# A decoder layer in three token groups instead of two, with eight places for the weight stream of the first group

### Which function is being tuned?

```python
proj = x @ w_in
ua, va, q, k, v, r, gk_low, g_a, g_b = split(proj)
va_n = layernorm(gelu(va))
y_a = chunk_spatial_gate(gelu(ua), va_n, w_s, b_s)        # chunks of 128 positions
log_a = log_sigmoid(gk_low @ w_gk + b_gk) / TAU
o, S_new = gla(q * DK**-0.5, k, v, log_a, S0)             # recurrent over the tokens
y_b = silu(r) * rms_norm(o)
m = sigmoid(g_a) * (y_a @ w_br_a) + sigmoid(g_b) * (y_b @ w_br_b)
x1 = layernorm(ALPHA * x + m @ w_o)
# product-key experts: 8 heads, 16 of 128*128 rows for each token and head
idx, gate = choose(x1 @ w_q, keys)
h = gelu(einsum('thkd,td->thk', u_tab[idx], x1))
x2 = layernorm(ALPHA * x1 + einsum('thk,thkd->td', gate * h, v_tab[idx]))
x3 = x2 + (p @ w_pe) * sigmoid(x2 @ w_pg)
```

### Which lines change?

There are three groups: tile 0, tile 1, and tiles 2, 3 with the sample. Each streams all weights, so there are 144 blocks instead of 96. The first group alone runs ahead of the gathers. The second is spread over the slots from step -1, slot 2 to step 5, slot 2, the third from step 5, slot 3 to step 13, slot 6. The blocks held in other buffers and the late half of `bra` are gone; instead the weight stream has eight places up to the first `w_q` block, four of them in the buffers of the v rows, and four places from then on. Two u buffers that were lent for steps 1 to 4 are gone too. Operations on all columns of a group now run on 128 columns in the first two groups (256 before).

```diff
-TILES = ((0, 1), (2, 3, NT))
-NG = (256, 256 + S)
+TILES = ((0,), (1,), (2, 3, NT))
+LAST = len(TILES) - 1
+NG = (128, 128, 256 + S)
+SECOND_BY, THIRD_FROM = (5, 2), (5, 3)
...
+def span(g):
+
+    return local(g) if g < LAST else slice(0, CW)
...
+def single(g):
+
+    q, r, gb = columns(g, "q"), columns(g, "r"), columns(g, "gb")
+    v = [natural(g, "v", i) for i in range(4)]
+    att, o, kv, ot = ([("job", g, name, i, g) for i in range(2)] for name in ("att", "o", "kv", "ot"))
+    out = [("job", g, "low", 0)] if g == 0 else []
+    out += q[:2] + [("job", g, "decay", h) for h in range(H)] + [("soft", g)] + q[2:] + [("scan", g)] + columns(g, "k")
+    out += v[0] + [("decays", g)] + v[1] + v[2] + v[3]
+    out += [att[0], r[0], r[1], o[0], kv[0], r[2], att[1], r[3], r[4], o[1], kv[1], r[5], r[6], ("rms", g), r[7]]
+    gb = gb[4:] + gb[:4]
+    out += gb[:2] + ot + gb[2:] + columns(g, "brb")
+    if g:
+        out += spread_norm("normv", g)
+    for i in range(4):
+        out += natural(g, "va", i)
+    out += weave(columns(g, "ua"), [("vln", g, part) for part in range(2)])
+    out += weave(columns(g, "ga"), [("job", g, "z", half, g) for half in range(2)])
+    return out + (weave(columns(g, "bra"), spread_norm("norm1", g)) if g else columns(g, "bra"))
...
-    first, second, bra1 = choice(0, 0), choice(0, 1), branch(1)
-    out = mixers(0) + wo[0][:2] + [("first stats",)] + wo[0][2:] + x1[0] + [("row copy", 0)] + bra1[:1] + turn(0, "t1", 0) + wq[:1]
...
-    behind = spread_over(wq[3:PH] + turn(0, "t1", 1) + wq[PH:] + mixers(1) + close + wq2[:1], (-1, 7), (13, 6))
-    behind.update(spread_over(wq2[1:], (13, 10), (15, 15)))
+    first, second = choice(0, 0), choice(0, 1)
+    out = mixers(0) + wo[0][:2] + [("first stats",)] + wo[0][2:] + x1[0] + [("row copy", 0), ("job", 1, "low", 0)] + turn(0, "t1", 0)
...
+    behind = spread_over(wq[0][5:] + mixers(1) + wo[1] + x1[1] + turn(1, "t1", 1) + wq[1], (-1, 2), SECOND_BY)
+    for table in (spread_over(mixers(LAST) + close + wq2[:1], THIRD_FROM, (13, 6)), spread_over(wq2[1:], (13, 10), (15, 15))):
+        for at, events in table.items():
+            behind[at] = behind.get(at, []) + events
...
-STREAM = stream_of(0) + stream_of(1)
+STREAM = [b for g in range(len(TILES)) for b in stream_of(g)]
 AT = {b: s for s, b in enumerate(STREAM)}
-HELD = {b: n for n, b in enumerate(HELD_BLOCKS)}
+DEEP = STREAM.index((0, "wq", 0, 0))
+assert DEEP % (2 * RING) == 0
+
+
+def ring_places():
+
+    out, uses, holder = [], {}, {}
+    for s in range(len(STREAM)):
+        slot = s % (2 * RING if s < DEEP else RING)
+        out.append((slot, uses.get(slot, 0), holder.get(slot)))
+        uses[slot], holder[slot] = uses.get(slot, 0) + 1, s
+    return out
...
-EARLY_FROM, EARLY_TO = u_number(1, 3), u_number(5, 0)
-EARLY = [UB + 2, UB + 3]
-U_PLACE = places(UB, u_number(ITERS - 1, TOPK - 1) + 1, {EARLY_FROM: EARLY, U_LATE: [UB, UB + 1]},
-                 {slot: EARLY_TO for slot in EARLY})
+U_PLACE = places(UB, u_number(ITERS - 1, TOPK - 1) + 1, {U_LATE: [UB, UB + 1]})
...
+        ring += [at(O_VBUF + 2048 * i, KC, BC) for i in range(RING)]
+        ring_wide += [at(O_VBUF + 2048 * i, KC // 2, 512) for i in range(RING)]
...
-                if s >= RING:
-                    sp.wait_ge(pj_done, last_job(STREAM[s - RING]) + 1)
+                slot, _, held_by = RING_PLACE[s]
+                if held_by is not None:
+                    sp.wait_ge(pj_done, last_job(STREAM[held_by]) + 1)
...
             load_v_norm()
+            for s in range(RING, 2 * RING):
+                load_block(s)
             for j in range(2):
                 sp.dma_start(x1[:, j, :], x_all[cols(j), :]).then_inc(xr_in[j], 16)
             sp.dma_start(keysT, keys_t).then_inc(keys_in, 16)
...
+                elif slot < VB:
+                    pool.wait_ge(pj_done, last_job(STREAM[DEEP - 1]) + 1)
...
-                        last = mm(out[:, 0:at_cols.stop - at_cols.start], w[:, k, 128 * c:128 * c + 128], src[:, k, at_cols],
+                        last = mm(out[:, 0:ng], w[:, k, 128 * c:128 * c + 128], src[:, k, span(g)],
                                   start=k == 0, stop=k == KC - 1)
```

More of the change, by code:

```diff
@@ L61, in group @@
 def group(j):
-    return 0 if j < 2 else 1
+    return min(j, LAST)
 def rows(j):
@@ L88, in natural @@
     return [("job", g, name, i, j) for j in TILES[g]]
[L91 to L98, removed]
 def weave(a, b):
@@ L109, in weave, with spread_norm @@
     return out
-def spread_norm(name):
-    return [("job", 1, name, i, c) for i in range(2) for c in range(2)]
+def spread_norm(name, g=LAST):
+    return [("job", g, name, i, c) for i in range(2) for c in range(2)]
+def single(g):
[15 more added lines that the diff above has]
+    return out + (weave(columns(g, "bra"), spread_norm("norm1", g)) if g else columns(g, "bra"))
 def mixers(g):
+    if g < LAST:
+        return single(g)
     j0, j1 = TILES[g][:2]
@@ L122, in mixers @@
     v = [natural(g, "v", i) for i in range(4)]
[L123 to L128, removed]
+    out = q + columns(g, "k") + low + [("scaled",)] + v[0] + decay + [("soft", g)] + v[1] + [("scan", g)] + v[2] + [("decays", j0)]
+    out += v[3] + [("decays", j1), ("decays", NT)]
     r = columns(g, "r")
@@ L134, in mixers @@
     gb = gb[4:] + gb[:4]
[L135 to L150, removed]
+    out += ot[j0] + [("job", g, "sk", 0, NT)] + gb[:1] + ot[j1]
+    for h in range(H):
+        out += [("head", h)] + [("job", g, "outer", h, pair) for pair in range(4)] + [("query", h)]
+        out += gb[2 * h + 1:min(2 * h + 2, 7)] + [("job", g, "os", h, NT)] + gb[2 * h + 2:min(2 * h + 3, 7)]
+    va = [natural(g, "va", i) for i in range(4)]
+    out += [("rms", NT)] + gb[7:] + va[0] + ot[NT] + va[1] + va[2] + va[3]
+    out += columns(g, "brb") + spread_norm("normv")
     vln = [("vln", j, part) for j in TILES[g] for part in range(2)]
-    out += weave(ua, vln)
+    out += weave(columns(g, "ua"), vln)
     out += weave(columns(g, "ga"), [("job", g, "z", half, j) for j in TILES[g] for half in range(2)])
-    out += weave(columns(g, "bra"), spread_norm("norm1")) if g else branch(0)
-    return out
+    return out + weave(columns(g, "bra"), spread_norm("norm1"))
 def out_rows(g):
@@ L171, in cost @@
         return 3.5
-    if e[0] == "job" and late(e):
-        return 2.2
+    if e[0] == "job" and e[1] < LAST and e[2] in ("q", "k", "r", "gb", "ua", "ga", "bra", "brb"):
+        return 2.0
     if e[0] == "job":
@@ L197, in rest @@
 def rest(j):
-    return turn(1, "t2", j) + [("job", 1, w, s, j) for s in range(4) for w in ("pg", "pe")]
+    return turn(LAST, "t2", j) + [("job", LAST, w, s, j) for s in range(4) for w in ("pg", "pe")]
 def choice(j, h):
@@ L259, in plan @@
     x1 = [[("x1", j, part) for part in range(2)] for j in range(NT + 1)]
-    wo = [[("job", 0, "wo", i, j) for i in range(4)] for j in TILES[0]]
-    wq = [("job", 0, "wq", i, j) for j in TILES[0] for i in range(PH)]
-    first, second, bra1 = choice(0, 0), choice(0, 1), branch(1)
-    out = mixers(0) + wo[0][:2] + [("first stats",)] + wo[0][2:] + x1[0] + [("row copy", 0)] + bra1[:1] + turn(0, "t1", 0) + wq[:1]
[L264 to L268, removed]
-    behind = spread_over(wq[3:PH] + turn(0, "t1", 1) + wq[PH:] + mixers(1) + close + wq2[:1], (-1, 7), (13, 6))
-    behind.update(spread_over(wq2[1:], (13, 10), (15, 15)))
+    wo = [[("job", j, "wo", i, j) for i in range(4)] for j in range(LAST)]
+    wq = [[("job", j, "wq", i, j) for i in range(PH)] for j in range(LAST)]
+    first, second = choice(0, 0), choice(0, 1)
+    out = mixers(0) + wo[0][:2] + [("first stats",)] + wo[0][2:] + x1[0] + [("row copy", 0), ("job", 1, "low", 0)] + turn(0, "t1", 0)
+    out += wq[0][:1] + first[:2] + wq[0][1:2] + first[2:4] + second[:2] + wq[0][2:3] + first[4:5] + second[2:3] + wq[0][3:4]
+    out += first[5:] + second[3:4] + wq[0][4:5] + second[4:6]
+    close = out_rows(LAST) + [e for j in TILES[LAST] for e in x1[j]]
+    close += [e for j in TILES[LAST] for e in turn(LAST, "t1", j)]
+    wq2 = queries(LAST)
+    behind = spread_over(wq[0][5:] + mixers(1) + wo[1] + x1[1] + turn(1, "t1", 1) + wq[1], (-1, 2), SECOND_BY)
+    for table in (spread_over(mixers(LAST) + close + wq2[:1], THIRD_FROM, (13, 6)), spread_over(wq2[1:], (13, 10), (15, 15))):
+        for at, events in table.items():
+            behind[at] = behind.get(at, []) + events
     behind.setdefault((END, 10), []).append(("order", NT - 1))
@@ L276, in plan @@
         for e in events:
-            if e[:3] == ("job", 1, "wo"):
+            if e[0] == "job" and e[1] and e[2] == "wo":
                 takes.setdefault(divmod(TOPK * n + k + 1, TOPK), []).append(("take", e))
@@ L286, in plan @@
                 behind.setdefault(divmod(TOPK * at[0] + at[1] + 3 + k, TOPK), []).append(("take", e))
-    taken = [[("take", e)] for e in wo[1]] + [[e] for e in x1[1]]
-    for k, events in zip((2, 3, 5, 6, 8, 10), taken):
-        behind[-1, k] = events + behind.get((-1, k), [])
```

(155 more changed lines are left out.)

71 lines of the change are left out of this document (27 added, 44 removed).

### Where does the old version spend its time?

One profiled execution on the slowest core, in us unless ns is written; L12 is line 12 of the kernel. 1 busy time (PEld: TensorE's weight loads), 2 busy tenths in 40 slices (PEclk: granted clock), 3 DMA queues, 4 the chain that ended last, 5 costly groups with the idle time before them and its releaser, 6 DMA issues.

```text
span 1852.2 us, 20994 instructions
## 1 busy us (share of the span) xinstructions
PE 1626.7 (88%) x7330; PEld 938.0 (51%) x7330; DVE 1166.1 (63%) x3034; ACT 427.5 (23%) x861; POOL 1003.0 (54%) x1069
## 2 busy tenths in 40 slices
PE   8999998999888899999996997788776677888797
PEld 7888897876555465656662563123321111141134
DVE  1120226967687764776768665778887858776642
ACT  2330202224442122232211222111322111130122
POOL 0000003655565555655566766667777777776775
PEclk9999999999997799999998999999999999999999
DMA  7335634999999999999999999999999999999997
GB/s 297 137 117 221 230 114 190 369 413 411 395 400 413 414 384 411 412 412 409 411 410 386 380 411 413 408 408 409 408 409 409 409 410 393 409 405 375 408 409 288
DMA packets 173190, 672.22 MB, mean 363 GB/s; under 512 B 20727, under 2 KB 24439, under 8 KB 159262
## 3 DMA queue, kind: packets, MB, share of 16 engines
q0 software_dynamic: 151520, 546.94, 74.7%
q1 hardware_dynamic: 21422, 123.81, 17.2%
q10 hardware_dynamic: 144, 0.13, 0.0%
HBM read 663.40 MB, written 7.41 MB: 362 GB/s over the span
## 4 chain that ended last, share of the span: by engine, by line
PE 45%; DMA 23%; DVE 16%; POOL 9%; issue 5%; ACT 2%; SPq 0%; ACTq 0%; DVEq 0%; POOLq 0%
PE PJ L1762 17%; DMA at<-in_u_tab,idx 12%; DMA at<-in_v_tab,idxV 10%; PE PJ L1635 8%; PE Y L1810 6%; DVE at L1496 6%; PE PJ L1619 5%; POOL at L787 4%; POOL at L769 4%; PE PJ L1646 2%; DVE at L1363 1%; PE PJ L1721 1%; PE PJ L1658 1%; PE PJ L1712 1%; PE PJ L1728 0%
## 5 line engine op out<-in xcount | busy, mean ns | idle before, releaser
L769 POOL DMA_INDIRECT at<-in_u_tab,idx x512 | 484.5, 946 | 557.0 <-DVEq L1381 300.8
L1496 DVE CUSTOM_DVE_ANT_0 at<-at,XD 128x1024 f32<-128x1024 f32 x512 | 615.4, 1215 | 221.1 <-DMA at<-in_u_tab,idx 209.8
L1810 PE MATMUL Y<-at,at 128*32 128x512 f32 x1920 | 563.5, 636 | 126.9 <-DMA at<-in_v_tab,idxV 123.1
L787 POOL DMA_INDIRECT at<-in_v_tab,idxV x512 | 487.7, 953 | 262.6 <-issue 133.9
L1762 PE MATMUL PJ<-at,at 128*128 128x264 f32 (+2 forms) x1920 | 411.7, 373 | 10.3 <-ACT at L947 4.3
L1762 PEld LDWEIGHTS PJ<-at,at 128*128 128x128 f32 x1920 | 344.6, 192 | 83.1 <-issue 21.3
L1810 PEld LDWEIGHTS Y<-at,at 128*32 128x32 f32 x1920 | 118.7, 114 | 508.3 <-DMA at<-in_v_tab,idxV 284.7
L1635 PE MATMUL PJ<-at,at 128*128 128x256 f32 (+2 forms) x960 | 220.6, 388 | 4.8 <-DVE at L1338 2.6
L1635 PEld LDWEIGHTS PJ<-at,at 128*128 128x128 f32 (+2 forms) x960 | 166.7, 177 | 56.4 <-issue 11.9
L1619 PE MATMUL PJ<-at,at 128*128 128x256 f32 (+1 forms) x640 | 142.1, 380 | 0.0
L1619 PEld LDWEIGHTS PJ<-at,at 128*128 128x128 f32 (+1 forms) x640 | 107.2, 170 | 33.2 <-issue 6.6
(11 more groups left out here) (280 smaller groups left out, 1368.8 us busy)
## 6 DMA issues: line engine op xcount, KB each, us to landing
at<-in_w_blk SPq DMA_DIRECT2D x72, 1024.0 KB, 7.9
at<-in_w_q SPq DMA_DIRECT2D x16, 1024.0 KB, 9.0
at<-in_w_o SPq DMA_DIRECT2D x8, 1024.0 KB, 7.5
at<-in_u_tab,idx POOLq DMA_INDIRECT x512, 13.7
at<-in_v_tab,idxV POOLq DMA_INDIRECT x512, 12.1
at<-in_state SPq DMA_DIRECT2D x4, 1024.0 KB, 8.1
out_st_s<-at SPq DMA_DIRECT2D x4, 1024.0 KB, 8.7
at<-in_w_pg SPq DMA_DIRECT2D x2, 2048.0 KB, 13.2
```

The source lines that it names most:

```text
L769: pool.indirect_dma_start(ubuf[slot], None, u_tab, bass.IndirectOffsetOnAxis(rows_of, 0)).then_inc(u_in[slot], 16)
L787: pool.indirect_dma_start(vbuf[slot], None, v_tab, bass.IndirectOffsetOnAxis(rows_of, 0)).then_inc(v_in[slot], 16)
L1496: v.tensor_tensor_reduce(out=t, in0=t, in1=XD[:, :], scale=1.0, scalar=0.0, op0=ALU.mult, op1=ALU.add, accum_out=hraw[:, n % 2, k:k + 1]). ...
L1810: last = mm(Y[32 * c:32 * c + 32, s, :], wpadV[d // PAIR % 2][:, g, :], vbuf[slot][:, 512 * s:512 * s + 512], start=False, stop=final)
```

### How fast was the old version?

| what | before |
|---|---|
| device time, median of 3 | 1853.95 us (1850.29 to 1855.82) |
| the profiled execution's own time | 1853.95 us |
| span of the profile | 1852.2 us |
| TensorE (PE) busy | 1626.7 us, 88% |
| VectorE (DVE) busy | 1166.1 us, 63% |
| GpSimd (POOL) busy | 1003.0 us, 54% |
| DMA moved | 672.22 MB, mean 363 GB/s |
| first gather issued | 303.07 us |
| weight blocks of 1024 KB | 72 of `w_blk`, 16 of `w_q`, 8 of `w_o` |
| gathers | 512 of `u_tab`, 512 of `v_tab`, 546.94 MB in all |

### What was predicted before the run?

The prediction took transfers to bound the kernel from the first gather on, except TensorE in the last group's stretch: 190 + 3 + 350 + 550 + 852 = 1945 us, told as 1940 us, range 1893 to 1975 us, slower 0.87.

### Did it help?

The edit cost 3.6% of the run time.

| | before | after |
|---|---|---|
| device time, median | 1854.05 us (1850.29 to 1855.82) | 1921.63 us (1915.12 to 1925.0) |
| ratio, 95% interval | | 1.0361 (1.034 to 1.0381) |
| span of the profile | 1852.2 us | 1923.1 us |
| first gather issued | 303.07 us | 187.52 us |
| DMA moved | 672.22 MB | 722.70 MB |

The kernel is 3.6% slower. In the second part of the page after, the span is cut into 40 equal slices of 48 us; PE is in tenths, the last line is the rate of the transfers.

The account below looks back on a forecast made before the run.

Parts of the forecast that it names:

- The first gather near 190 us: Ahead of the gathers: shorter work on TensorE lets the first gather start near 190 us, 113 us sooner.
- 128 columns cost half of 256: First pass: 768 records at 115 ns instead of 219 ns each, which removes about 80 us.
- Waits for early weights: Ahead of the first gather: waiting for early weights gives back some 7 us of the gain.
- A term of 3 us: An unexplained 3 us in the forecast's sum, between the first gather's 190 us and the second group's 350 us.
- A third pass over the weights: Behind the first gather: some 47 more weight blocks, 49 MB, take 121 us at 408 GB/s.
- The second group's stretch stays with the transfers: Slots of the second group: about 142 MB, held by transfers, take some 350 us.
- The third group's stretch goes over to TensorE and takes 550 us: Step 5, slot 3 to step 13: TensorE needs about 550 us, the 189 MB 464 us, so 86 us more.
- the sums: Third group's stretch: additions of gathered v rows take 106 us of TensorE's time.
- the group's own work: Third group's stretch: the last group itself asks TensorE for some 436 us.
- the hand-overs: Third group's stretch: hand-overs raise TensorE's 542 us to about 550 us.
- Nothing changes behind step 13: From step 13 to the end: the time stays at 852 us.
- The other side: Last group's stretch: TensorE's work hides behind transfers, first group ends nearer 180 us: 1850 us; faster 0.06, within 0.3% 0.07.

### Why the forecast of 1940 us, slower, held, and which of its terms were off

**Main cause.** The kernel takes 1921.63 us instead of 1854.05 us because TensorE holds up the stretch of slots in which the third group's mixers run. (A slot is one gathered row of u and one of v for each token of a tile, a step is 16 slots; the sums are TensorE's weighted additions of the gathered v rows.) That group kept all its work, but got the slots from step 5, slot 3 to step 13, slot 6 instead of from step 0, slot 13 on. There, from 530 to 1060 us, TensorE was busy for 515.5 of 530 us and VectorE for 308, while the transfers fell to 357 GB/s. Before the change TensorE and the transfers were both nearly full over the whole of steps -1 to 13 (94% busy, 408 GB/s from 590 to 1000 us). With half of the third group's column products (those that run over all columns of the group) left out the stretch fell from 530 to 479 us, with the transfers full, and the kernel took 1872.11 us. With half of that group's weight bytes left out the stretch stayed at 529 us and the kernel took 1918.36 us. With the border between the second and the third group moved from step 5 to step 3, and no other change, it took 1886.78 us.

**The sum.** Against the old span of 1852.2 us the new one of 1923.1 us is 70.9 us longer. The first gather comes 115.6 us sooner, the slots up to step 13, slot 6 are longer by 872.5 - 697 = 175.5 us, the rest is longer by 863 - 852 = 11 us. The 175.5 us split by the bytes: those slots moved 328.6 MB (342.5 us at 407 GB/s and 530 us at 357) instead of 281.8 MB; the 46.8 MB more are 115 us at 407 GB/s. The other 60 us are put down to the transfers that TensorE held up in the third group's stretch; 51 us of them went away when half of its column products did. So the earlier start and the bytes of the third weight pass cancel to a microsecond, and what remains is the crowded stretch and the 11 us behind it.

The steps of the forecast, one by one:

1. *The first gather near 190 us, since TensorE fills the first pass and 128 columns cost half of 256.* Right: 187.5 us. A record of 128 columns cost 116 ns against 219 ns for 256. Waits for early weights were put at 7 us and were smaller: 1.6 us for weight blocks and 5.4 us for the first tokens, of which the old kernel had 4.4 us as well. With four places for the weights instead of eight the first gather came only 4.9 us later and the kernel took 1928.67 us, so TensorE and not the stream held this pass. A term of 3 us that the forecast adds behind the first gather has no row; the measured stretches, 187.5 + 342.5 + 530 + 863 us, add up to the span without it.
2. *A third pass over the weights brings 49 MB behind the first gather, about 121 us at 408 GB/s.* Right: 50.5 MB more in all, 46.8 MB of them in the slots up to step 13. With half of the second group's weight bytes left out (25 MB, 62 us at that rate) the kernel took 1873.25 us, 48 us less; that stretch fell from 342.5 to 291.9 us, with TensorE busy for 262 us and the DMA share still at 1.00.
3. *The second group's stretch stays with the transfers, some 350 us.* Right: 342.5 us at a DMA share of 1.01. The Trainium skill, "DMA: Bandwidth & Descriptors", section Specifications, has a fabric ceiling of 435 GB/s and an HBM limit of about 358 GB/s for one core; the 407 GB/s held here for 342.5 us stay below the first and pass the second, so here the measured rate decides.
4. *The third group's stretch goes over to TensorE and takes 550 us.* Right in mechanism, 20 us too long. The mis-sized term is the sums: 106 us of busy time were carried over from the old kernel, and they measured 72.2 us. Their groups, before (590 to 1000 us) and after (530 to 1060 us):

```profile
L1810 PE MATMUL Y<-at,at 128*32 128x512 f32 x518 | 106.4, 662 | 14.2 <-DMA at<-in_v_tab,idxV 14.1
```

```profile
L1789 PE MATMUL Y<-at,at 128*32 128x512 f32 x523 | 72.5, 650 | 0.0
```

   A record cost 204 ns before and 138 ns after, where no idle time stands ahead of it, as the v rows lay ready. In the second group's stretch of the new kernel, where TensorE waits 23.9 us for v rows, the same records cost 294 ns (70.57 us for 240). So this busy time holds waiting as well. Two smaller terms were too short: the group's own work, taken as 436 us, was 515.5 - 72.2 = 443 us, and the hand-overs, taken as 8 us, were 14.5 us in which TensorE stood idle.
5. *Nothing changes behind step 13, 852 us.* Off by 11 us: 863 us. About half of them lie at its start, where the first 40 us moved 295 GB/s at a granted clock of 0.70:

```profile
1060.00:1100.00 40.00, 21.05 (x105) 13.14 (x98) 34.70 (x81) 10.61 (x24) 21.64 (x22) 0.70 0.84 295
1100.00:1923.00 823.00, 658.87 (x2664) 241.15 (x2661) 575.79 (x1506) 166.34 (x326) 571.79 (x611) 0.96 1.01 398
```

   In the old kernel the 40 us after the same slot moved 350 GB/s at 0.87; the 2.2 MB less are 5 us at 407 GB/s. TensorE is busy for 21 of the 40 us there. Its waits in them are all for the transposition of the third group's x1 (L1719), behind VectorE's normalisation and ScalarE's copy:

```profile
PE PJ L1719 <- DVE at L1199: 10.4, 3, 8.2
PE PJ L1719 <- ACT at L889: 8.6, 1, 8.6
```

   In the old kernel TensorE waited 6.4 us for the same copy in its 40 us, and not for the normalisation. The crowded stretch is not the reason: with half of the third group's column products left out, where the transfers filled the stretch, these waits were 8.9 and 8.6 us, and the 40 us moved 307 GB/s. Why the normalisation comes late, and where the other half of the 11 us lies, stays open.
6. *The other side: all of it hides behind the transfers, 1850 us.* Not reached in any run here. With the border at step 3 the two stretches took 836.6 us for 328.7 MB, against 808 us that these bytes take at 407 GB/s; the kernel was still slower than before by 1.62% (1.34 to 1.9). The bytes of the third weight pass are paid for by the earlier start, so by this sum the 33 us that remain are mostly the two stretches, still below the full rate with TensorE 94% busy in the second of them, and some 8 us behind step 13.

The forecast's terms added up to 1945 us, told as 1940. The mechanism held; that the number came this close is in part luck, as the terms up to step 13 were 33 us too long together (20 of them in the third group's stretch) and the 11 us missing behind it made good a third of that.

### What carries over to other kernels?

When work is spread behind a stream of transfers, count both sides for each stretch, not for the whole kernel: here TensorE's busy time hardly changed (1626.7 and 1657.5 us), but 515.5 us of it met slots with only 189 MB to transfer, 464 us at 407 GB/s, and those slots took 530 us. A smaller first group buys an earlier start at the price of one more pass over the weights; where the rest is bound by transfers, set the bytes of that pass at the rate of the full stretch against the time gained, 115 us against 115.6 us here, before anything else is built. A busy time taken from a stretch in which the engine waits for data can be too long for one in which the data lie ready: 106 us against 72.2 us for the same sums here.

### What was not expected of the hardware?

The busy time of the sums, TensorE's additions of gathered v rows, fell from 204 to 138 ns a record where their rows were there ahead of them, without a change in their shape and at nearly the same granted clock (0.94 and 0.95). And 407 GB/s held over 342.5 us with weights and gathers mixed, as 409 GB/s did in the old kernel from 1200 to 1400 us, where nearly all transfers are gathers; the mix cost hardly any rate.
